# Down projection of four of five feed-forward blocks as seven products of halves

**Profile.** One profiled execution on the slowest core, in us unless ns is written; L12 is line 12 of the kernel. 1 busy time (PEld: TensorE's weight loads), 2 busy tenths in 40 slices (PEclk: granted clock), 3 DMA queues, 4 the chain that ended last, 5 costly groups with the idle time before them and its releaser, 6 DMA issues.

```text
span 1795.6 us, 21414 instructions
## 1 busy us (share of the span) xinstructions
PE 1781.8 (99%) x8255; PEld 1462.6 (81%) x8255; DVE 1084.3 (60%) x1236; ACT 855.5 (48%) x1225; POOL 323.0 (18%) x288
## 2 busy tenths in 40 slices
PE   9999999999999999999999999999999999999999
PEld 7888888888668888888888888888888888888887
DVE  5775375378855777457447773673556367753752
ACT  7554254248764755245346552552322275542541
POOL 0330030029850122012001200210113002200300
PEclk9999999999999999999999999999999999999999
DMA  6666366222113576356326762762233336763661
GB/s 184 148 153 175 71 153 175 71 71 82 59 36 118 100 185 162 105 125 170 104 71 142 159 169 71 155 173 71 82 106 95 110 74 145 157 172 70 156 173 47
DMA packets 144593, 217.54 MB, mean 121 GB/s; under 512 B 8096, under 2 KB 59500, under 8 KB 144492
## 3 DMA queue, kind: packets, MB, share of 16 engines
q1 hardware_dynamic: 116940, 153.24, 26.4%
q0 software_dynamic: 27520, 62.92, 20.5%
q10 hardware_dynamic: 32, 0.01, 0.0%
HBM read 193.08 MB, written 2.10 MB: 109 GB/s over the span
## 4 chain that ended last, share of the span: by engine, by line
PE 90%; DVE 4%; ACT 2%; DMA 1%; POOL 1%; issue 1%; SPq 0%; DVEq 0%; ACTq 0%; POOLq 0%
PE bank L1733 28%; PE bank L1735 28%; PE bank L1734 28%; PE bank L1819 2%; PE bank L1745 1%; DMA raw<-raw 1%; DVE w_lo L1220 1%; DVE conv L1479 1%; POOL conv L701 1%; ACT w_hi L793 1%; ACT tap_prod L1034 1%; PE bank L2115 0%; PE bank L2131 0%; DMA x<-in_x 0%; DVE neg_max L1628 0%
## 5 line engine op out<-in xcount | busy, mean ns | idle before, releaser
L1220 DVE TENSOR_TENSOR w_lo<-raw,w_hi 128x1024 fp32r<-128x1024 f32 x444 | 584.9, 1317 | 526.7 <-ACT w_hi L793 525.8
L793 ACT ACTIVATE w_hi<-raw 128x1024 fp32r<-128x1024 f32 x444 | 470.6, 1060 | 722.5 <-PE bank L1735 677.3
L1733 PE MATMUL bank<-w_hi,xg_hi 128*128 128x512 f32 x800 | 315.3, 394 | 1.0 <-DVE w_lo L1220 0.9
L1735 PE MATMUL bank<-w_hi,xg_lo 128*128 128x512 f32 x800 | 311.9, 390 | 0.0
L1734 PE MATMUL bank<-w_lo,xg_hi 128*128 128x512 f32 x800 | 311.3, 389 | 0.0
L1733 PE MATMUL bank<-w_hi,h_hi 128*128 128x512 f32 x704 | 275.7, 392 | 0.0
L665 POOL DMA_DIRECT2D raw<-in_ffn_w_up x80 | 109.3, 1366 | 918.2 <-DVE w_lo L1220 917.9
L1735 PE MATMUL bank<-w_hi,h_lo 128*128 128x512 f32 x704 | 274.2, 389 | 0.0
L1734 PE MATMUL bank<-w_lo,h_hi 128*128 128x512 f32 x704 | 273.9, 389 | 0.0
L1733 PE MATMUL bank<-w_hi,s_hi 128*128 128x512 f32 x480 | 188.0, 392 | 0.0
L1735 PE MATMUL bank<-w_hi,s_lo 128*128 128x512 f32 x480 | 186.8, 389 | 0.0
(11 more groups left out here) (226 smaller groups left out, 2072.8 us busy)
## 6 DMA issues: line engine op xcount, KB each, us to landing
raw<-in_ffn_w_down SPq DMA_DIRECT2D x88, 512.0 KB, 4.7
raw<-in_ffn_w_gate SPq DMA_DIRECT2D x80, 512.0 KB, 4.5
raw<-in_ffn_w_up POOLq DMA_DIRECT2D x80, 512.0 KB, 7.2
raw<-in_ffn_w_up SPq DMA_DIRECT2D x40, 512.0 KB, 5.5
raw<-raw POOLq DMA_DIRECT2D x40, 512.0 KB, 7.4
raw<-in_od_w_in SPq DMA_DIRECT2D x24, 512.0 KB, 3.7
raw<-in_ev_w_in SPq DMA_DIRECT2D x20, 512.0 KB, 3.8
raw<-in_ffn_w_gate SPq DMA_DIRECT2D x16, 256.0 KB, 2.9
```

Source lines behind the costliest of these rows:

```text
L793: act.activation(w_hi[:, stage(n), :], raw[:, one.slot, :], ACT.Copy).then_inc(whi_ready, 1)
L1220: dve.tensor_tensor(w_lo[:, stage(n), :], raw[:, pieces[n].slot, :], raws(w_hi[:, stage(n), :]), ALU.subtract)\
L1733: pe.matmul(dst, a[0], b[0], start=start, stop=False, skip_group_check=more)
L1735: return pe.matmul(dst, a[1], b[0], start=False, stop=stop, skip_group_check=more)
```

**Old kernel.**

- time, median of 3 (lowest to highest): 1798.02 us (1797.08 to 1798.43)
- the profiled execution: time, span: 1797.43 us, 1795.6 us
- TensorE matmul busy, instructions: 1781.8 us (99%), 8255
- VectorE busy, instructions: 1084.3 us (60%), 1236
- ScalarE busy, instructions: 855.5 us (48%), 1225
- GpSimd busy, instructions: 323.0 us (18%), 288
- granted TensorE clock: 1.0 throughout

**Reference program.**

```python
D_MODEL, SEQ, DEPTH, D_FF, FFN_RES = 1024, 512, 2, 2816, 0.5
...
def rmsnorm(x, g):
    xf = x.astype(jnp.float32)
    y = xf * lax.rsqrt(jnp.mean(xf * xf, axis=-1, keepdims=True) + EPS)
    return (y * g.astype(jnp.float32)).astype(x.dtype)

def swiglu(x, w_gate, w_up, w_down):
    return (jax.nn.silu(x @ w_gate) * (x @ w_up)) @ w_down
...
def reference(x, ffn1_norm, ffn1_w_gate, ffn1_w_up, ffn1_w_down, mix_norm,
              ffn2_norm, ffn2_w_gate, ffn2_w_up, ffn2_w_down,
              ev_w_in, ev_b_f, ev_conv_w, ev_conv_b, ev_conv_norm, ev_q_norm,
              ev_k_norm, ev_w_out, od_w_in, od_conv_w, od_w_out):
    for layer in range(DEPTH):
        x = x + FFN_RES * swiglu(rmsnorm(x, ffn1_norm[layer]), ffn1_w_gate[layer],
                                 ffn1_w_up[layer], ffn1_w_down[layer])
        h = rmsnorm(x, mix_norm[layer])
        if layer % 2 == 0:
            i = layer // 2
            x = x + even_mixer(h, ev_w_in[i], ev_b_f[i], ev_conv_w[i], ev_conv_b[i],
                               ev_conv_norm[i], ev_q_norm[i], ev_k_norm[i], ev_w_out[i])
        else:
            i = layer // 2
            x = x + odd_mixer(h, od_w_in[i], od_conv_w[i], od_w_out[i])
        x = x + FFN_RES * swiglu(rmsnorm(x, ffn2_norm[layer]), ffn2_w_gate[layer],
                                 ffn2_w_up[layer], ffn2_w_down[layer])
    return x
```

**Patch.** Of every feed-forward, the down projections of blocks 0 and 1 become one unit "S" of seven products of halves, those of blocks 2 and 3 another; the tail and block 4 (six tiles of 128) remain one direct unit "D". ScalarE keeps a full copy of the turned hidden tiles, VectorE makes four sums of their quarters (X7, X5, X6, X3) and the sums' low parts. Each of the seven products is added to one or more quarters of x straight from PSUM, partly after accumulating on an earlier one. The products gate times up are all on VectorE.

```diff
-    UNITS = [("U", 0), ("U", 1), ("U", 2), ("D", 0), ("U", 3), ("U", 4), ("D", 1)]
-    BLOCKS, CHUNKS_D = 5, 2
+    UNITS = [("U", 0), ("U", 1), ("U", 2), ("S", 0), ("U", 3), ("U", 4), ("S", 1), ("D", 0)]
+    BLOCKS, SEVENS = 5, 7
+    TURNED = {1: 0, 2: 1, 4: 2, 5: 3}
+    SUMMED = {2: 0, 5: 1}
+    FINISHED = {0: 2, 1: 4}
...
-    def quadrant(f, i, name, kp):
+    def h_half(tensor, place, half):
+        return tensor[:, place:place + QUART, half * HALF:(half + 1) * HALF]
+    H_F32 = {"A11": (PLACE_65, 0), "A21": (PLACE_65, 1), "A12": (PLACE_37, 0), "A22": (PLACE_37, 1)}
+    H_SUM = {"X3": (PLACE_37, 0), "X7": (PLACE_37, 1), "X6": (PLACE_65, 0), "X5": (PLACE_65, 1)}
+    H_ORDER = ("X7", "X3", "X6", "X5")
+    H_MADE = {"X7": 2, "X3": 4, "X6": 4, "X5": 4}
+    def h_f32(name):
+        place, half = H_F32[name]
+        return h_half(h_full, place - PLACE_37, half)
+    def h_sum(name):
+        place, half = H_SUM[name]
+        return h_half(h_summed, place - PLACE_37, half)
+    def seven_no(f, q):
+        return SEVENS * f + q
+    def quadrant(f, q, name, kp):
         ffn, layer, _ = FFNS[f]
+        kind, i = UNITS[q]
         row, col = int(name[1]) - 1, int(name[2]) - 1
+        if kind == "S":
+            wd = t_in[ffn + "_w_down"][layer].rearrange("(k p) n -> p k n", p=P)
+            k = 8 * i + 4 * row + 2 * kp
+            return wd[:, k:k + 2, col * N:(col + 1) * N]
         ww = t_in[ffn + ("_w_gate", "_w_up")[col]][layer].rearrange("(k p) n -> p k n", p=P)
         return ww[:, 4 * row + 2 * kp:4 * row + 2 * kp + 2, i * N:(i + 1) * N]
...
-            def hidden2(f, i, b):
-                n = 2 * block_no(f, i) + b + 1
-                pool.wait_ge(c22_added, n)
-                pool.wait_ge(g2_acted, n)
-                place = q7_place(i)[:, b, :]
-                pool.tensor_tensor(place, place, c21_place(i)[:, b, :], ALU.mult).then_inc(h2_made, 1)
...
+            def h_sum_hi(f, p, name):
+                act.wait_ge(hx_made, 4 * (2 * f + p) + H_MADE[name])
+                act.activation(h_half(h_hi, *H_SUM[name]), h_sum(name), ACT.Copy, scale=-1.0 if name == "X6" else 1.0)\
+                    .then_inc(hshi_ready, 1)
...
+            def h_parts(f, p, step):
+                to, a, b, op = (("X7", h_f32("A11"), h_f32("A21"), ALU.subtract), ("X5", h_f32("A22"), h_f32("A21"), ALU.subtract),
+                                ("X6", h_sum("X5"), h_f32("A11"), ALU.add), ("X3", h_sum("X6"), h_f32("A12"), ALU.subtract))[step]
+                made = 4 * (2 * f + p)
+                dve.wait_ge(hf_ready, 16 * f + 8 * p + (8 if step else 4))
+                if step:
+                    dve.wait_ge(hx_made, made + step)
+                dve.tensor_tensor(h_sum(to), a, b, op).then_inc(hx_made, 1)
+            def h_sum_lo(f, p, name):
+                hi, lo = raws(h_half(h_hi, *H_SUM[name])), h_half(h_lo, *H_SUM[name])
+                dve.wait_ge(hshi_ready, 4 * (2 * f + p) + H_ORDER.index(name) + 1)
+                if name == "X6":
+                    dve.scalar_tensor_tensor(lo, h_sum(name), -1.0, hi, ALU.mult, ALU.subtract).then_inc(hslo_ready, 1)
+                else:
+                    dve.tensor_tensor(lo, h_sum(name), hi, ALU.subtract).then_inc(hslo_ready, 1)
+            def product_add(n, piece, banks, half, j, factor, first, before):
+                for b in range(2):
+                    dve.wait_ge(unit_done, piece)
+                    if before is not None:
+                        dve.wait_ge(s_added, 16 * n + before + b + 1)
+                    elif n % 2:
+                        dve.wait_ge(s_added, 16 * n + first)
+                    to = rows_block(2 * half + b, j)
+                    dve.scalar_tensor_tensor(to, bank[banks[b]][:, :], factor, to, ALU.mult, ALU.add).then_inc(s_added, 1)
+            def sum_out(f, q):
+                n, z, end = 2 * f + UNITS[q][1], role(f, q, "Z"), UNIT_AT[f][q] + 14
+                product_add(n, end, z, 0, 1, -0.5, 12, 2)
+                product_add(n, end, z, 1, 1, -0.5, 14, 6)
...
+                        if (s, b) == (6, 1) and q + 1 in SUMMED:
+                            h_parts(f, SUMMED[q + 1], 0)
+                        if (s, b) == (5, 0) and summed is not None:
+                            h_parts(f, summed, 1)
+                        if (s, b) == (5, 1) and summed is not None:
+                            h_parts(f, summed, 2)
+                            h_parts(f, summed, 3)
+                        if s == 6 and summed is not None:
+                            h_sum_lo(f, summed, H_ORDER[b])
...
+            def sum_unit(f, q, i):
+                at_, n, block = UNIT_AT[f][q], 2 * f + i, FINISHED[i]
+                pair_a, pair_b = raw_pair(f, q)[:2]
+                z, a, second = (role(f, q, r) for r in "ZAB")
+                for s in range(7):
+                    if s == 2:
+                        product_add(n, at_ + 4, a, 0, 1, -0.5, 2, None)
+                    if s == 4:
+                        product_add(n, at_ + 8, a, 1, 1, -0.5, 6, None)
+                    if s == 5:
+                        product_add(n, at_ + 10, z, 1, 0, 0.5, 8, None)
+                    for b in range(2):
+                        split_lo(at_ + 2 * s + b + 2)
+                        if s == 0:
+                            block_before(f, block, b)
+                        if i and s == 1:
+                            hidden1(f, block, b)
+                        if (s, b) == (1, 1):
+                            product_add(n, at_ + 2, z, 0, 0, 0.5, 0, None)
+                        if s == 2:
+                            t2 = raw[:, 2 * pair_b + b, :]
+                            dve.tensor_tensor(t2, t2, raw[:, 2 * pair_a + b, :], ALU.add).then_inc(t2_ready, 1)
+                        if (s, b) == (3, 0):
+                            product_add(n, at_ + 6, second, 0, 0, 0.5, 4, 0)
+                        if (s, b) == (3, 1):
+                            h_sum_lo(f, i, "X6")
+                        if i and s == 4:
+                            hidden2(f, block, b)
+                        if (s, b) == (5, 0):
+                            h_sum_lo(f, i, "X5")
+                        if (s, b) == (6, 0):
+                            product_add(n, at_ + 12, a, 1, 0, 0.5, 10, 8)
+                        if i and s == 6:
+                            hidden(f, None, b)
...
+                if kind == "S":
+                    left, right = slice(b * P, (b + 1) * P), slice(HALF + b * P, HALF + (b + 1) * P)
+                    if name == "P1":
+                        return h1_hi[:, k, left], h1_lo[:, k, left]
+                    place, ts = {"P3": (PLACE_37, left), "P2": (PLACE_2, left), "P7": (PLACE_37, right),
+                                 "P6": (PLACE_65, left), "P4": (PLACE_2, right), "P5": (PLACE_65, right)}[name]
+                    return h_hi[:, place + k, ts], h_lo[:, place + k, ts]
...
+                    if kind == "S":
+                        if s == 0:
+                            pe.wait_ge(hlo_ready, tile_no(f, 2 * i, 3) + 1)
+                        if s == 1:
+                            pe.wait_ge(hslo_ready, 4 * n_sum + 2)
+                        if s == 2:
+                            pe.wait_ge(hlo_ready, tile_no(f, 2 * i + 1, 3) + 1)
+                        if s == 3:
+                            pe.wait_ge(s_added, 16 * n_sum + 4)
+                        if s == 4:
+                            pe.wait_ge(hslo_ready, 4 * n_sum + 3)
+                        if s == 5:
+                            pe.wait_ge(s_added, 16 * n_sum + 8)
+                        if s == 6:
+                            pe.wait_ge(s_added, 16 * n_sum + 10)
+                            pe.wait_ge(hslo_ready, 4 * n_sum + 4)
+                    else:
+                        if s == 3:
+                            pe.wait_ge(q3_copied, g)
+                        if s == 4:
+                            pe.wait_ge(p1_copied, g)
+                        if s == 5:
+                            pe.wait_ge(q7_copied, g)
+                        if s == 6:
+                            pe.wait_ge(c21_copied, g)
...
+                    if kind == "S" and i and s == 5:
                         hidden_tail(f, 0)
                         hidden_tail(f, 1)
-                    if was and was[0] == "U" and s in (2, 3):
-                        hidden(f, was[1], 2 * s - 4)
-                        hidden(f, was[1], 2 * s - 3)
```

More of the change, by code:

```diff
@@ L76, in raw_pair @@
         r = FIRST_PAIR[f]
-        step = (0, 1, 2, None, 2, 3, None)[q]
-        return [(r + 2 + step + n) % 3 for n in range(3)]
+        return [(r + 2 + q + n) % 3 for n in range(3)]
     pieces, loaded, last_in, t4_in = [], [0] * 6, [0] * 6, [0] * 6
@@ L195, in trunk @@
     sq = at("sq", [P, 2, S], f32, SQ)
-    cum = own("cum", [P, S])
+    HT_AT = room(4 * TB * TAIL)
+    h_tail = at("h_tail", [P, TB, TAIL], f32, HT_AT)
+    cum = at("cum", [P, S], f32, HT_AT)
```

(96 more changed lines are left out.)

127 lines of the change are left out of this document (65 added, 62 removed).

**Predicted.** TensorE, busy in 99% of the span, was taken as the bound: 192 fewer matmuls at 0.227 us save 43.5 us, less about 5 us lost to VectorE's bursts and short distances, giving 1759 us, range 1753 to 1772 us.

**Effect.** New time over old: 0.9858, so faster.

The changed kernel took 1772.02 us (median of four runs, 1770.66 to 1772.95) against 1797.55 us of the kernel before in the same rounds: ratio 0.9858, 95% interval 0.9841 to 0.9875, or 25.5 us less. The profiled execution has a span of 1768.9 us, 26.7 us less than before.

A forecast was written before the change was run, and what follows sets the result against it.

The forecast's parts named there:

- what bounds the kernel: Whole kernel: TensorE bounds it, busy in 99% of the span, and all the removed matmuls lie on the path.
- the price of a matmul: Down projections: a 512-column matmul costs 0.227 us, not its record's 0.392; 192 fewer are worth 43.5 us.
- VectorE's work fits: Fuller S unit: VectorE's operations take 35 us against 38.1 us of matmuls, so they fit, at over 90%.
- The rival: 28 fourteen-piece units: slower VectorE operations beside denser transfers, 1.8 us lag each, 50 us lost, about 1805 us; slower by over 0.2%: 0.03.
- the allowance of 1 to 2 us lost in each feed-forward: All feed-forwards: VectorE bursts and short distances cost 1 to 2 us each, about 5 us in all.
- crowds of up to 4.4 us between two splits: VectorE in S units: bursts up to 4.4 us, against 2.7 us for a piece, use most of three stages' lead.
- the place I feared: End of the second S unit: turning the tail and block 4 has short distances; covered by the allowance of about 5 us.

The follow-up runs named there:

- both moves: Against the change: X3's sum made one step later ahead of S, X6's low part one step earlier in S; 1767.71 us, ratio 0.9831.
- the reordered kernel: Against the change: X3 later, X6's low part earlier, sums of weights ahead of the first product's additions; 1763.94 us at full transfers, 1755.65 us with T4's cut.
- the kernel that hardly waited: Against the change: X3 later, X6's low part earlier, weights' sums first, T4's transfers in S cut to 64 of 1024 columns; 1755.65 us, ratio 0.9766.

**Why the prediction was right in its direction and wrong in its size.**

**The main cause.** The change made the kernel faster, 1772.0 against 1797.6 us, because TensorE bounds it and does 192 fewer matmuls of 0.227 us, worth 43.5 us. It gave back about 16 us of that because VectorE, which has time enough in sum, delivers two results late in or just ahead of the eight new units of the down projection (each of seven products of halves): the low part of one sum of hidden tiles, X6 (10.8 us in all), and the low part of each unit's first piece of weights (4.8 us). With the same operations in another order both waits went to zero. A third late arrival, a transfer that follows one of VectorE's sums of weights, hides behind them. With a new order and that transfer shortened as well (most of the sum left unfinished), the same matmuls took 1755.65 us, 42.1 us less than before: nearly the whole 43.5.

**Right: what bounds the kernel, and the price of a matmul.** I took 0.227 us, the distance of two starts, and not the 0.39 us of a record, since records overlap. By the record the saving would have been 75 us. Matmuls fell from 8255 to 8063. With VectorE reordered and the transfer shortened the kernel gained 42.1 us and 1.4 us of waits were left in the new units, together the 43.5 us of this price.

**Right: VectorE's work fits.** I summed 35 us of work for VectorE in the fuller new unit, against 38.1 us of matmuls. With VectorE reordered and the transfer shortened all of it, 1484 instructions, ran in 1258.1 us within a span of 1753.6 us, with TensorE 99% busy. There VectorE was busy 37.4 of the 39.1 us of the fuller unit in the second feed-forward (some instructions of its neighbours included), so it fits, and at over 90%. The rival, that VectorE's operations grow slower beside denser transfers and it lags in every unit, did not come about: the median split of a piece took 1225 ns before and after, and inside the gate-and-up units of the changed kernel no spacing of matmuls exceeds 0.36 us.

**Wrong: the allowance of 1 to 2 us lost in each feed-forward, about 5 us in all.** This is the step that failed. The waits came to 15.6 us in the four, and the time came out 13 us above the forecast of 1759 us, just past the end of the range at 1772. (The other 2.4 of the 13 us are in none of these waits.) The allowance was for crowds of up to 4.4 us between two splits, the operations that make the low parts of the weights. That kind of loss came, at about the size allowed: the first split of each new unit stood behind three sums and two additions, 4.8 us. What the forecast put at nothing is a result that is no split and has a deadline of its own. The low part of the sum X6 was counted as work but not as something that TensorE waits for. It stood behind a split and two additions that were needed later, and held TensorE up by 1.05 us in the first new unit of a feed-forward and by 1.6 to 1.9 us in the second: 10.8 us. When both were moved and nothing else, these waits went to zero.

**Wrong: the place I feared.** I named the turning of the tail and of block 4 at the end of the second new unit of a feed-forward as a short distance. In the changed kernel no spacing over 0.36 us stands at those transposes.

**Not seen: a third deadline behind the other two.** With both moves alone the kernel took 1767.7 us, 4 to 5 us better than the change instead of 15, since TensorE then waited 9.7 us at the 12th and 13th of a new unit's 14 pieces for T4, a sum of weights that VectorE begins and an accumulating transfer ends. In the second new unit of the second feed-forward of the change that transfer arrived 9.6 us after its issue. With VectorE's part of T4 also put ahead of two additions the kernel took 1763.9 us; counted from the unit's start the transfer was then issued 0.7 to 1.0 us earlier in the second new unit of each feed-forward and about 0.4 us later in the first, and 5.8 us of the 9.7 remained. Shortened to a sixteenth as well, 1755.65 us. Shortened without the new order it brought 1 us (1771.0 us), within the scatter of the runs, as it was hidden. So the loss of the change as it stands is VectorE's order, and the transfer is the next limit; which of the two one mends first decides what one sees.

The waits for X6, for a unit's first split and at the 13th piece have one form: an instruction that TensorE needs stands, in VectorE's order, behind one that is not urgent or that itself waits. With X6 moved, an addition whose input was done at about 857.7 us started at 861.87 us, behind a split ahead of which VectorE had idled for 3.65 us. The Trainium skill ("TensorE: Matmul & The Clock Gate", section "Architectural detail: the array is 16× 32×32, not 1× 128×128") states that ScalarE's and VectorE's queues are strictly in order, and this trace agrees with it. The wait at the 12th piece is the late transfer itself.

Open: what delays T4's second transfer. In one new unit of the change its first transfer, of the same 512 KB, landed 4.8 us after its issue and the second after 9.6 us; cut to 32 KB in the reordered kernel they took 2.2 and 6.9 us. So in that unit the second takes nearly 5 us longer than the first at either size (in the other units 4.3 to 4.7 us longer at full size, 2.9 to 4.7 us when cut), and most of its lateness is not its size. Between the two GpSimd issues another accumulating load of 512 KB, and the DMA engines were 97% busy in that stretch (848 to 866 us); no run takes that load or the others away.

**What to carry to other kernels.**

When a change takes work from the bounding engine and hands work to one that "fits", list what the bounding engine waits for by name, and for each the place of its producer in that producer's order; a busy share says nothing about it: in the second feed-forward's two new units VectorE was busy 87 and 91% of the time in the change, and 89 and 96% in the kernel that hardly waited. Put what is waited for ahead of what merely frees something later. Expect waits to hide one another: after a move, look where the next spacing beyond the normal opens before concluding that the move was worth little.

**What was not expected of the hardware.**

Before the change GpSimd made 24 of the products gate times up, in twelve pairs, and twelve of VectorE's 444 splits lasted over 3 us, 3.69 us in the mean, against a median of 1.225. The timelines of the kernel before, GpSimd and VectorE, show one such pair:

```profile
683.01 3.02 POOL L651 TENSOR_TENSOR q<-q,turn 128x512 f32<-128x512 f32 x2
...
683.48 3.65 DVE L1220 TENSOR_TENSOR w_lo<-raw,w_hi 128x1024 fp32r<-128x1024 f32 x1 [0.17 <-ACT w_hi L793]
```

The split ends only after both of GpSimd's products. With the products on VectorE none of its 492 splits lasts over 3 us (the mean fell from 1317 to 1248 ns), so VectorE takes on 24 products of 0.6 us, 14 us, and is rid of twelve delays of about 2.4 us, 29 us. TensorE hardly waited for those delays before, so this moved the time little, as far as the traces tell; it was not tried by itself. The Trainium skill ("SBUF — State Buffer", section "SBUF: two separate sides") states that a VectorE operation with two inputs in SBUF and a GpSimd operation that reads SBUF exclude each other for whole instructions. The rows agree: the split has two such inputs, and 3.65 us is its own 1.22 us and most of the two products' 3.02 us.
